# Moving the rotation tables of a state-space layer into the attention part, on GpSimd

### What is the reference?

```python
def reference(x, c, ...):
    cond = jax.nn.silu(c)
    for layer in range(2):
        mod = cond @ ada_w[layer] + ada_b[layer]
        sh_m, sc_m, g_m, sh_f, sc_f, g_f = jnp.split(mod, 6, axis=-1)
        h = _modulate(_rmsnorm(x, norm_mix_g[layer]), sh_m, sc_m)
        m = _attn_lru_mixer(h, ...) if layer % 2 == 0 else _s5_mixer(h, ...)
        x = x + g_m[:, None, :] * m
        h = _modulate(_rmsnorm(x, norm_ffn_g[layer]), sh_f, sc_f)
        x = x + g_f[:, None, :] * _hier_moe(h, ...)
    return _rmsnorm(x, final_g)

# in _s5_mixer: a complex diagonal recurrence over the positions
    mag = jnp.exp(lr * dt)
    ab_re, ab_im = mag * jnp.cos(li * dt), mag * jnp.sin(li * dt)
    h_re, h_im = scan(ab_re, ab_im, bu_re, bu_im)
```

### What does the change do?

GpSimd builds the small tables (`E1`, `E2`) and the sixteen pieces right after `s5c` is there, ahead of its other work, and not after `b_tables` in layer 0's experts. The small tables get a place of their own in `work`; the staging rows are now the two halves of `grow`, one for cosines and one for sines, each with its own semaphore. The last wait for the stores leaves GpSimd; ScalarE waits for all of them before `gate_row(0)`. The code that builds the tables is otherwise the same.

```diff
@@ tiles of the attention part
+        E2 = w3(o, 2, NQT, 16); o += 2 * NQT * 16
+        E1 = w3(o, 2, NQT, 8); o += 2 * NQT * 8
+        Ew = w3(o, 5, NQT); o += 5 * NQT
+        rtmp = w3(o, HALF); o += HALF
+        Et = grow[:, 0:HALF].rearrange("p (m n) -> p m n", m=2)
+        rot_st = [grow[:, 0:HALF], grow[:, HALF:]]
@@ tiles of the experts
-        Et = w3(o, 2, NQT * 8)
-        stage = w3(o, HALF); o += HALF
-        rtmp = w3(o, HALF); o += HALF
+        bt1 = w3(o, NQT, CH); o += HALF
+        bt2 = w3(o, NQT, CH); o += HALF
@@ SyncE, before it reads the tables back
-                    sp_.wait_ge(S("rot_out"), 32 * KD)
+                    for v in range(2):
+                        sp_.wait_ge(S(f"rot_out{v}"), 16 * KD)
@@ GpSimd
-            pool.wait_ge(S("xr_ps"), 2)
+            pool.wait_ge(S("s5c_ready"), 1)
+            w32 = lambda m: Ew[:, m, :]
...
+            for table, steps in ((E2, (1, 2, 4, 8)), (E1, (1, 2, 4))):
...
+            for k in range(KD):
...
+                for v, (p1, p2, p3, p4, op) in enumerate(((e1c, e2c, e1s, e2s, ALU.subtract),
+                                                          (e1s, e2c, e1c, e2s, ALU.add))):
+                    stage = rot_st[v]
+                    if k:
+                        pool.wait_ge(S(f"rot_out{v}"), 16 * k)
+                    g.tensor_tensor(t4(stage), outer(p1), inner(p2), ALU.mult)
+                    ch.link(g.tensor_tensor(t4(rtmp), outer(p3), inner(p4), ALU.mult))
+                    ch.link(g.tensor_tensor(stage, stage, rtmp, op))
+                    pool.dma_start(rot_d[:, k, v, :], stage).then_inc(S(f"rot_out{v}"), 16)
             for v, name in enumerate(("s5_b_re", "s5_b_im")):
                 pool.dma_start(Bl[:, v, :, :], a[name][0].rearrange("(q g) p c -> (g p) q c", g=2)).then_inc(
                     S("bl_in"), 16)
...
             pool.sem_inc(S("b_tables"), 1)
-
-            w32 = lambda m: Ew[:, m, :]
...
-                    if k or v:
-                        pool.wait_ge(S("rot_out"), 16 * (2 * k + v))
...
-            pool.wait_ge(S("rot_out"), 32 * KD)
@@ ScalarE
             def gate_row(n):
                 act.wait_ge(S("grow_ps"), n + 1)
+                if n == 0:
+                    for v in range(2):
+                        act.wait_ge(S(f"rot_out{v}"), 16 * KD)
```

More of the change, by code:

```diff
@@ L183, in build @@
         assert o <= WORK - 2 * KD * P, o
+        E2 = w3(o, 2, NQT, 16); o += 2 * NQT * 16
+        E1 = w3(o, 2, NQT, 8); o += 2 * NQT * 8
+        Ew = w3(o, 5, NQT); o += 5 * NQT
+        rtmp = w3(o, HALF); o += HALF
+        assert o <= WORK, o
+        Et = grow[:, 0:HALF].rearrange("p (m n) -> p m n", m=2)
+        rot_st = [grow[:, 0:HALF], grow[:, HALF:]]
         mixT = yg[:, 0:2, :].rearrange("p a (k t) -> p (a k) t", t=T)
@@ L235, in build @@
         H0 = w3(o, 2, KD, P)
-        E2 = w3(o, 2, NQT, 16)
-        E1 = w3(o + 2 * NQT * 16, 2, NQT, 8)
-        Ew = w3(o + 3 * NQT * 16, 5, NQT)
         Bl = w3(o, 2, NQT, CH)
@@ L243, in build @@
         s5r = yg[:, 2:4, :].rearrange("p a (r n) -> p (a r) n", n=P)
-        bt1 = stage.rearrange("p (q c) -> p q c", c=CH)
-        bt2 = rtmp.rearrange("p (q c) -> p q c", c=CH)
         Cn = yg[:, 2:4, :].rearrange("p v (k n) -> p v k n", n=P)
@@ L469, in _ @@
                     [P, NG * EPG])).then_inc(S("small_in"), 16)
-            pool.wait_ge(S("xr_ps"), 2)
+            pool.wait_ge(S("s5c_ready"), 1)
+            w32 = lambda m: Ew[:, m, :]
+            g.tensor_tensor(w32(2), s5c[:, 1, :], s5c[:, 1, :], ALU.mult)
+            g.tensor_tensor(w32(3), s5c[:, 2, :], s5c[:, 2, :], ALU.mult)
+            ch.link(g.tensor_tensor(w32(4), s5c[:, 1, :], s5c[:, 2, :], ALU.mult))
+            g.tensor_tensor(w32(0), w32(2), w32(3), ALU.subtract)
+            ch.link(g.tensor_scalar(w32(1), w32(4), 2.0, None, ALU.mult))
@@ new lines, in _ @@
+            for table, steps in ((E2, (1, 2, 4, 8)), (E1, (1, 2, 4))):
+                Ec, Es = table[:, 0, :, :], table[:, 1, :, :]
+                g.memset(Ec[:, :, 0:1], 1.0)
+                ch.link(g.memset(Es[:, :, 0:1], 0.0))
+                for n_ in steps:
+                    c_b = w32(0).unsqueeze(2).to_broadcast([P, NQT, n_])
+                    s_b = w32(1).unsqueeze(2).to_broadcast([P, NQT, n_])
+                    te = [Et[:, m, 0:NQT * n_].rearrange("p (q n) -> p q n", n=n_) for m in range(2)]
+                    g.tensor_tensor(te[0], Ec[:, :, 0:n_], c_b, ALU.mult)
+                    ch.link(g.tensor_tensor(te[1], Es[:, :, 0:n_], s_b, ALU.mult))
+                    ch.link(g.tensor_tensor(Ec[:, :, n_:2 * n_], te[0], te[1], ALU.subtract))
+                    g.tensor_tensor(te[0], Ec[:, :, 0:n_], s_b, ALU.mult)
+                    ch.link(g.tensor_tensor(te[1], Es[:, :, 0:n_], c_b, ALU.mult))
+                    ch.link(g.tensor_tensor(Es[:, :, n_:2 * n_], te[0], te[1], ALU.add))
+                    g.tensor_tensor(w32(2), w32(0), w32(0), ALU.mult)
+                    g.tensor_tensor(w32(3), w32(1), w32(1), ALU.mult)
+                    ch.link(g.tensor_tensor(w32(4), w32(0), w32(1), ALU.mult))
+                    g.tensor_tensor(w32(0), w32(2), w32(3), ALU.subtract)
+                    ch.link(g.tensor_scalar(w32(1), w32(4), 2.0, None, ALU.mult))
@@ new lines, in _ @@
+            for k in range(KD):
+                outer = lambda e: e[:, 4 * k:4 * k + 4, :].unsqueeze(3).to_broadcast([P, 4, 8, 16])
+                inner = lambda e: e[:, 4 * k:4 * k + 4, :].unsqueeze(2).to_broadcast([P, 4, 8, 16])
+                t4 = lambda v: v.rearrange("p (q a j) -> p q a j", q=4, a=8)
+                e1c, e1s, e2c, e2s = E1[:, 0], E1[:, 1], E2[:, 0], E2[:, 1]
+                for v, (p1, p2, p3, p4, op) in enumerate(((e1c, e2c, e1s, e2s, ALU.subtract),
[7 more added lines that the diff above has]
+                    pool.dma_start(rot_d[:, k, v, :], stage).then_inc(S(f"rot_out{v}"), 16)
@@ L481, in _ @@
             pool.wait_ge(S("bl_in"), 32)
-            pool.wait_ge(S("s5c_ready"), 1)
             pool.wait_ge(S("ada_used"), ADA_EARLY)
```

### Where does the old version spend its time?

The page is one execution under the profiler, slowest core; times in us unless marked ns, Lnnn a source line. Parts: engine busy times, 40 slices in busy tenths (PEclk is TensorE's granted clock), DMA queues, the critical chain, the costliest instruction groups (busy, mean ns, idle before and its releaser), DMA issues.

```text
span 916.0 us, 12808 instructions
## 1 busy us (share of the span) xinstructions
PE 843.4 (92%) x5255; PEld 453.5 (50%) x5256; DVE 310.6 (34%) x694; ACT 190.6 (21%) x310; POOL 167.6 (18%) x258
## 2 busy tenths in 40 slices
PE   3899999989999998989689999789999899999993
PEld 1377644655464643644546544434444554654641
DVE  1547233571221500631699510621000311312315
ACT  1402331411311311311500100410001212213111
POOL 2301010398434343510023100000000000000000
PEclk9999999999999999989889999989999999999997
DMA  9999999569999999996996892206866299999991
GB/s 328 329 381 309 387 362 368 201 231 398 395 397 400 396 396 400 395 392 240 390 370 246 288 355 92 92 2 215 312 242 246 96 391 395 392 399 390 397 375 70
DMA packets 126288, 285.32 MB, mean 311 GB/s; under 512 B 7092, under 2 KB 8388, under 8 KB 125992
## 3 DMA queue, kind: packets, MB, share of 16 engines
q1 hardware_dynamic: 123552, 277.88, 82.3%
q0 software_dynamic: 1984, 5.21, 1.9%
q10 hardware_dynamic: 712, 1.67, 0.5%
HBM read 279.50 MB, written 5.24 MB: 311 GB/s over the span
## 4 chain that ended last, share of the span: by engine, by line
PE 78%; DMA 9%; DVE 7%; SPq 4%; issue 1%; ACT 1%; DVEq 0%; ACTq 0%
PE PS L1614 17%; PE PS L1633 12%; PE PS L1641 8%; PE PS L1657 7%; PE PS L1919 6%; PE PS L1617 6%; DMA ring<-in_moe_w 5%; PE PS L1383 3%; PE PS L1455 3%; PE PS L1572 3%; PE PS L1353 3%; SPq L341 2%; DMA ring<-in_ab_w_in 2%; DMA ring<-in_ada_w 2%; DVE work L1198 2%; PE PS L1438 2%
## 5 line engine op out<-in xcount | busy, mean ns | idle before, releaser
L1633 PE MATMUL PS<-ring,work 128*64 128x512 f32 (+1 forms) x512 | 128.6, 595 | 0.3 <-DMA ring<-in_moe_w 0.3
L1614 PE MATMUL PS<-ring,hT 128*64 128x256 f32 x896 | 112.4, 395 | 4.6 <-DMA ring<-in_moe_w 4.6
L1614 PE MATMUL PS<-ring,yg 128*64 128x256 f32 x896 | 107.6, 383 | 0.0
L1219 DVE TENSOR_TENSOR work<-work,PS 128x512 f32<-128x512 f32 x32 | 22.0, 686 | 197.9 <-PE PS L1614 149.7
L1614 PEld LDWEIGHTS PS<-ring,hT 128*64 128x64 f32 x896 | 64.0, 141 | 47.9 <-issue 12.8
L1614 PEld LDWEIGHTS PS<-ring,yg 128*64 128x64 f32 x896 | 65.2, 139 | 33.9 <-issue 2.2
L1641 PE MATMUL PS<-work,xhat 128*128 128x256 f32 (+1 forms) x256 | 74.7, 440 | 7.9 <-issue 7.3
L1633 PEld LDWEIGHTS PS<-ring,work 128*64 128x64 f32 (+1 forms) x512 | 42.9, 143 | 74.9 <-issue 71.9
L1223 DVE COPY yg<-PS 128x512 f32<-128x512 f32 x32 | 22.1, 691 | 145.3 <-PE PS L1633 145.3
L1657 PE MATMUL PS<-yg,grow 64*128 64x512 f32 (+1 forms) x256 | 68.0, 606 | 0.0
L1641 PEld LDWEIGHTS PS<-work,xhat 128*128 128x128 f32 x256 | 46.8, 198 | 38.4 <-issue 22.0
(11 more groups left out here) (353 smaller groups left out, 983.7 us busy)
## 6 DMA issues: line engine op xcount, KB each, us to landing
ring<-in_moe_w SPq DMA_DIRECT2D x96, 2048.0 KB, 17.8
ring<-in_ada_w SPq DMA_DIRECT2D x20, 2048.0 KB, 17.6
work<-in_ada_w SPq DMA_DIRECT2D x4, 2048.0 KB, 15.9
ring<-in_s_glu_w SPq DMA_DIRECT2D x4, 2048.0 KB, 16.4
ring<-in_ab_w_in SPq DMA_DIRECT2D x3, 2048.0 KB, 25.6
ring<-in_ab_w_out SPq DMA_DIRECT2D x2, 2048.0 KB, 21.2
rot_tables<-work POOLq DMA_DIRECT2D x16, 256.0 KB, 5.7
ring<-rot_tables SPq DMA_DIRECT2D x2, 2048.0 KB, 10.9
```

What stands on the lines that cost most here:

```text
L1219: v.tensor_tensor(he[:, e % 2, :], he[:, e % 2, :], bank[1], ALU.mult).then_inc(S("he_ready"), 1)
L1614: last = mm(dst[64 * u:64 * u + 64, 0:256], hg[k][:, e * P:e * P + 64], w[:, k, 256 * u:256 * u + 256], start=k == 0, stop=k == KD - 1)
L1633: last = mm(dst, left[:, at:at + (64 if narrow else P)], w[:, c4, h * HALF:(h + 1) * HALF], start=c4 == 0, stop=c4 == KF - 1)
```

### How fast was the old version?

| what | value |
|---|---|
| kernel before, median of 3 | 915.39 us |
| profiled execution, own time | 917.71 us |
| its span | 916.0 us |
| TensorE matmul busy | 843.4 us (92%) |
| VectorE busy | 310.6 us (34%) |
| ScalarE busy | 190.6 us (21%) |
| GpSimd busy | 167.6 us (18%) |
| moved from and to HBM | 285.32 MB, mean 311 GB/s |
| chain that ended last | 78% TensorE, 9% DMA, 7% VectorE |
| `rot_tables` stores | 16 of 256 KB, 5.7 us each from issue to landing |

### What was predicted before the run?

The prediction took TensorE to set the end almost everywhere, with a new wait for the table stores: 19.1 us of delay minus 4.3 given back is +14.8, plus about 1 for the clock, making 931 us, range 923 to 938.

### Faster or slower?

The edit cost 2.2% of the run time.

The kernel after takes 936.05 us, the median of 4 runs (932.79 to 936.78), against 915.29 us for the kernel before (4 runs; the first 3 gave 915.39). The ratio is 1.0218, 95% interval 1.0192 to 1.0245: some 2.2% slower, and the interval has 2% inside it. The span of the profiled execution went from 916.0 to 934.8 us, 18.8 us more, where the medians are 20.8 us apart.

A forecast was written before the change was run, and what follows sets the result against it.

The forecast's parts named there:

- this wait: Before the attention gate row: ScalarE may not write it in `grow` until all sixteen table stores have landed.
- the last landing: End of the table stores: the last goes out at 164.8 us and lands near 170.6.
- The first store: Table build: small tables end near 90.3 us, a half takes 3.7 us, so it goes out at 94.0.
- the fifteen steps to the last: Table stores: 9.5 us per pair on two staging rows, from 94.0 us to the last store at 164.8.
- 19.1 us for a delay: Residual add before router and experts: ends at 177.2 us where it ended at 158.1 before.
- the visible wait for weights: Layer 0's experts: taking 4 MB of stores out of the stream gives back 4.3 us and little more.
- the restart after the wait: TensorE after idling some 18 us: may restart at a lower clock, about 1 us added.
- The prediction's rival: Staging rows never wait, last landing near 164 us, experts give back some 15 us: near 913 us; faster had chance 0.05.

### Why was the prediction right in direction and short by five microseconds?

The prediction was 931 us, in a range of 923 to 938, slower with a chance of 0.92. Measured were 936.05 us.

**The main cause.** The change made the attention gate row wait for the table stores, and TensorE with it, so that the residual add ended 26.2 us later in the trace. GpSimd stages the rotation tables in the two halves of the tile that takes the attention gate row, and ScalarE may not write the row before all sixteen stores have landed. The last landed at 177.6 us; the row could have been written at 149.8. TensorE waited 27.8 us for the residual add behind it, where it had waited 1.5 us before. With the gate row in another tile and nothing else moved, the kernel took 921.06 us (ratio 1.0063 against 1.0218). Taking the wait out gave back some 14 of the 20 us; it is not more because another cost then shows, told below. The prediction named this wait and its place on the path, and that step held.

**Where the table build ends.** The prediction put the last landing at 170.6 us by adding durations of the same work where it stood before, among layer 0's experts. It was 177.6. The first store went out at 95.4 and not 94.0, and the fifteen steps to the last took 76.7 us and not 70.8. This term was mis-sized, 19.1 us for a delay that measured 26.2. Both halves of a step were longer than there. GpSimd's three operations of a piece took 3.7 us on the mean and not 3.4, and the median landing took 6.0 us and not 5.7. Groups of GpSimd in the kernel after, from 91 to 178 us: busy, mean ns. Behind them stand two operations, one of GpSimd and one of VectorE, that overlap and are both longer than alone (1.26 and 1.22 us).

```profile
L512 POOL TENSOR_TENSOR grow<-grow,work 128x512 f32<-128x512 f32 x16 | 21.5, 1342 | 1.3
L510 POOL TENSOR_TENSOR grow<-work 128x512 f32<-128x512 f32 x16 | 19.4, 1211 | 7.5 <-DMA rot_tables<-grow 7.2
L511 POOL TENSOR_TENSOR work<-work 128x512 f32<-128x512 f32 x16 | 18.4, 1150 | 0.0
...
123.61 2.18 POOL L512 TENSOR_TENSOR grow<-grow,work 128x512 f32<-128x512 f32 x1
...
124.70 2.17 DVE L1092 TENSOR_TENSOR hT<-work 128x1024 f32<-128x1024 f32 x1
```

The means among the experts, before, were 1268, 1048 and 1051 ns. The slowing is 21.5 + 19.4 + 18.4 - 20.3 - 16.8 - 16.8 = 5.4 us over all sixteen pieces, but some of it passed while GpSimd would have waited for a landing anyway. Along the chain from the first store to the last, the pieces on it took 3.6 us more than 3.4 us each, and the six landings on it 2.8 us more than 5.8 us each. These two make up the 5.9 us by which the fifteen steps were too long, but for 0.5; 1.4 us more came from the later first store, and the last landing took 0.3 less. VectorE was slowed too: two of its operations on 128 x 1024 took 2.17 and 2.22 us here and 1.22 before.

**What the prediction left out: the two engines slow each other.** This is hidden in the kernel after, because there GpSimd is done before the norm and the router run. It shows once the wait is gone. With the gate row in another tile and GpSimd's zeroing of the tile `H1` moved ahead of the last table pieces ("H1 zeroed early" below) the kernel took 920.0 us and its first gather (the first matmuls of the experts) began at 189.6 us; in the kernel before it was 176.9. With the last six of the sixteen pieces left out as well it took 909.1 us, gather at 177.9, and GpSimd was then done with everything ahead of the experts at 153 us. With those six computed, one product of each done twice, but not stored it took 921.4 us, gather at 188.1, and GpSimd was done at 183 us. So it is GpSimd's work beside VectorE's norm and router that costs some 12 us, and not the stores. Of the 10.2 us between the two gathers 3.5 were lost beside the products of the tables. The other 6.7 us were one small router operation, which ended with GpSimd's loads and memsets. Freeing the row alone did not make the placing pay (920.0 us, ratio 1.0041); no run here moves the loads and memsets as well. The Trainium skill, "SBUF — State Buffer", section "SBUF: two separate sides", says that VectorE and GpSimd share a pair of ports, an exclusive lock which one of them holds for a whole instruction. The runs agree in kind: an operation on 128 x 32 values that takes 0.18 us alone took 5.97 us with the gate row elsewhere and H1 zeroed early. They go further in length: it ended at 184.65 us with the last of four GpSimd instructions in a row (184.61), not with the one that ran when it began (180.17).

**What the experts give back.** The prediction took the visible wait for weights, 4.3 us, and the stretch gave 9.2 us. The 4.3 us were two waits, and not one as the prediction had it. This term was undersized because it left out what follows a wait. In the kernel before, the third group of experts took 68.3 us against 60.1 for an undisturbed one: 4.3 us of waiting, and 3.9 us in which the same matmuls ran at a lower granted clock (mean 0.95 over the group). With the tables' stores gone the group took 60.1 us at clock 1.00, also in the kernel without the last six pieces, whose experts began only 1 us later than before; so a late start is not the reason. With the gate row elsewhere and H1 zeroed early, 4 MB of stores that nobody needs were put back beside the experts: the time rose from 920.0 to 929.9 us and the experts took 7.9 us more. So stores in the weight stream do cost there, with no computing of GpSimd beside them, though here as waits alone: the granted clock stayed at 1.00 over the last three groups. The rest of the 9.2 us is an exchange: the small H0 tables now run beside VectorE's picks in the first group (69.5 us, 4.8 more) and not in the fourth (61.5, 5.8 less). With these tables held back until the first expert's output, the first group took 64.6 us.

**The clock.** One microsecond was added for the restart after the wait. It cost 2.6: eight matmuls took 6.30 us and not 3.70, after 27.8 us in which TensorE did nothing. The granted clock was 0.50 from 160 us to the end of that wait, the 1.2 GHz level, and 0.58 on the mean over the eight matmuls (1.00 before).

**The sum.** 19.1 us of delay, 1 for the clock and 4.3 given back made 15.8 in the forecast. By the two traces it was 26.2 + 2.6 - 9.2 - 0.8 = 18.8, where 0.8 is the rest of the kernel. Two terms were off by 7.1 and 4.9 us, and they had opposite signs; that the total came within 3 us of the traces is in part luck. The other 2 us of the five lie between the traced executions (18.8 us apart) and the medians (20.8 us apart).

**The way to the other side.** The prediction's rival had fast landings and some 15 us back from the experts, for 913 us. The staging rows did wait (7.2 us in all), the last landing came at 178 and not at 164, and the experts gave 9.2. So both of its conditions missed.

### What carries over to other kernels?

Before work is moved to an idle engine in an earlier stage, ask who needs its buffers next: the tables had slack until the experts' end, but their staging rows did not. Then price the work with its new neighbours; here GpSimd and VectorE slowed each other, and one small router operation on the path took 6 to 8.7 us and not 0.2, beside GpSimd's loads and memsets. And a stall of TensorE can be worth more than its wait: in the kernel before, two waits of 4.3 us in all had 3.9 us in slow matmuls behind them. It need not be: with 4 MB of stores beside the experts nine shorter waits made 8.9 us, and the clock stayed at 1.00.

### What did the runs show of the hardware that was not expected?

- A small VectorE operation can stand behind a whole run of GpSimd instructions. In the kernel with the gate row elsewhere one on 128 x 40 values started at 175.20 us and took 8.65 us (0.18 before). It ended at 183.85, and GpSimd's two load issues and four memsets ended at 183.80. Not every form suffers: beside the memsets of the kernel after (176.05 to 182.26 us) the residual's products out of PSUM and adds took 0.68 to 0.69 us, as before. Nor did the small tensor-tensor operations of the router suffer beside the issue of the first load: with H1 zeroed early they took 0.19 us from 176.89 to 178.65 us.
- The slowing goes both ways: a GpSimd product that took 1.05 us among the experts, before, took up to 2.13 us in the attention part of the kernel after.
- A store of 256 KB from GpSimd lands in about 6 us at the median while the DMA engines are busy throughout (share 0.96 to 1.05 from 80 to 180 us), against 5.7 us among the experts; the longest took 13.1 us in both kernels.
